# Two-layer streaming encoder on one core: the forget gates of the second projection computed with stationary weights, ahead of its first piece

## The chip, the core and the metric

The kernel runs on one core of a Trainium2 chip. A core has a matrix engine (TensorE; PE in the profile, PEld its weight loads), VectorE (DVE), ScalarE (ACT), GpSimd (POOL) and SyncE (SP), which run their own instruction streams and meet by semaphores. The on-chip memory is SBUF; TensorE writes into the banks of PSUM. DMA queues move data between the chip's main memory and SBUF. The metric is the time of one execution on the device in microseconds; a run of the kernel before takes 3768.91 us.

## The reference

One inference step of a two-layer encoder, for 1024 new prompt frames and 8 x 16 sample frames that continue cached streams. Layer 1 is differential attention and a squared-ReLU MLP. Then the residual stream is projected once to shared keys, values and log forget gates; layer 2 is attention with these and another MLP. What the change touches is the projection:

```
kvf = rmsnorm(h, norm_kv) @ w_kvf
bk, bv, fl = jnp.split(kvf, [B_QK, 2 * B_QK], axis=-1)
...
blogf = jax.nn.log_sigmoid(fl.astype(jnp.float32) + b_f.astype(jnp.float32)).astype(x.dtype)
```

D_MODEL is 1024, B_QK 1024, and fl has 16 columns, one for each head. So w_kvf has 1024 rows and 2064 columns.

## The kernel before

The program is a row of stages on one core: first projection (qkv), prompt and sample attention (pa, da), MLP (m0), second projection (kv), attention again (pb, db), MLP (m1). Each stage is a block that all engines enter together.

`project_phase` is used for both projections. The 1152 rows (1024 prompt, 128 sample) lie transposed in SBUF as `xt_hi` and `xt_lo`, eight tiles of 128 features (`KT`) by 1152 rows; in the trace of the second projection they are `b_xt_hi` and `b_xt_lo`. Every factor is held as the sum of a high part in the rounded type fp32r and a low part, the remainder, and a product is three matmuls: high by high, high by low, low by high (`product`, lines 144 to 146). The output columns are cut into six pieces of 512: two of keys, two of values, two of queries for layer 2. For every piece PE goes over nine groups of 128 rows (`RT`); a group is 8 x 3 = 24 products with 128 rows of x stationary and 512 columns of weights moving, into one of three banks (`acc`). VectorE empties a bank into `out_rows` (two slots, `ob`), times the row's norm factor `rstd` (line 360), and ScalarE's DMA queue stores it.

The weights of a piece come in four parts of two feature tiles. SP loads a part into `raw` (two slots; part n waits for the low part n-2), VectorE multiplies it by the norm's gain (`scale`, line 347), ScalarE copies the high part (`weight_high`, line 438), GpSimd subtracts to get the low part (line 240), and PE waits for it in group 0. From the second piece on this happens during the piece before, at every second group.

The forget gates ride along. Their 16 weight columns are loaded into `f_raw` behind the first two weight parts (line 215), scaled on VectorE behind the second part (line 404), and split by GpSimd into `f_hi` and `f_lo` ahead of the first low part (lines 234, 236). In piece 1, PE follows each of the nine groups with `forget_products(r)`: 8 x 3 products with the same rows of x stationary and 16 columns moving, into `f_acc`, 128 rows by 9 by 16. After piece 1, `forget_values` turns them into the log of a sigmoid: 14 steps on VectorE of 128 x 144 elements, an Exp and a Ln on ScalarE, and two stores.

Of the kernel before, what the change touches and what calls it, by code (L numbers as in the profile page):

```python
# [7 lines left out]
F32 = mybir.dt.float32  # L8
F32R = mybir.dt.float32r
ALU = mybir.AluOpType  # L10
# [3 lines left out]
P = 128  # L14
# [138 lines left out]
def project_phase(nc, core, tag, pieces, gains, first=None, forget=None):  # L153
# [4 lines left out]
    with ExitStack() as ctx:  # L158
# [24 lines left out]
        if forget:  # L183
            w_f, b_f, f_prompt, f_sample = forget
            fraw = sb("f_raw", [P, KT, 16])
            fhi, flo = sb("f_hi", [P, KT, 16], F32R), sb("f_lo", [P, KT, 16], F32R)
            fb = sb("f_bias", [P, 16])
            z, e, u, t, m = (sb(f"f_{x}", [P, RT, 16]) for x in "zeutm")
            facc = ps("f_acc", [P, RT, 16])
            s_fl, s_fs, s_fw, s_fm, s_fv, s_fa, s_fo = (sem(x) for x in ("fl", "fs", "fw", "fm", "fv", "fa", "fo"))  # L190
        block = ctx.enter_context(nc.Block())
        NW = PARTS * len(pieces)

# [1 line left out]
        def _(sp):  # L195
# [8 lines left out]
            if first:  # L204
                sp.dma_start(core.h[:, 0, :], rows_of(*core.x, 0)).then_inc(s_row[0], 16)
                sp.dma_start(core.const[:], table).then_inc(s_c, 16)
                load(0)
                load(1)
                for r in range(1, 3):
                    sp.dma_start(core.h[:, r, :], rows_of(*core.x, r)).then_inc(s_row[r], 16)  # L210
            else:
                load(0)
                load(1)
            if forget:
                sp.dma_start(fraw[:], w_f.rearrange("(k p) n -> p k n", p=P)).then_inc(s_fl, 16)
                sp.dma_start(fb[:], b_f.partition_broadcast(P)).then_inc(s_fl, 16)
            for n in range(2, NW):
                load(n)
                if first and n + 1 < RT:
# [10 lines left out]
        @block.gpsimd  # L230
        def _(pool):
            if forget:
                pool.wait_ge(s_fs, 1)
                pool.tensor_copy(fhi[:], fraw[:]).then_inc(s_fw, 1)
                pool.wait_ge(s_fw, 1)
                pool.tensor_tensor(flo[:], fraw[:], fhi[:].bitcast(F32), ALU.subtract).then_inc(s_fw, 1)
            for n in range(NW):
                k, slot = n % PARTS * KP, n // PARTS % 2
                pool.wait_ge(s_whi, n + 1)
                pool.tensor_tensor(wlo[:, slot, k:k + KP, :], raw[:, n % 2], whi[:, slot, k:k + KP, :].bitcast(F32),  # L240
                                   ALU.subtract).then_inc(s_wlo, 1)

        @block.tensor
        def _(pe):
# [7 lines left out]
                                           core.ident)  # L252
                    ins.then_inc(s_tp, 1)

            def forget_products(r):
                if r == 0:
                    pe.wait_ge(s_fw, 2)
                for k in range(KT):
                    x = [v[:, k, r * P:(r + 1) * P] for v in (core.xt_hi, core.xt_lo)]
                    ins = product(pe, facc[:, r, :], x, (fhi[:, k, :], flo[:, k, :]), k == 0, k == KT - 1)  # L260
                if r == RT - 1:
                    ins.then_inc(s_fm, 1)

            if first:
                pe.wait_ge(s_c, 16)
                turn(0)
            n = 0
            for i in range(len(pieces)):
                for r in range(RT):
# [11 lines left out]
                                      k == 0, k == KT - 1)  # L281
                    ins.then_inc(s_mm, 1)
                    n += 1
                    if forget and i == 1:
                        forget_products(r)

        @block.vector
        def _(dve):
            rotations = [0]

            def forget_values():

                dve.wait_ge(s_fm, 1)
                dve.tensor_tensor(z[:], facc[:], rstd[:].unsqueeze(2).to_broadcast([P, RT, 16]),
                                  ALU.mult).then_inc(s_fv, 1)
                dve.wait_ge(s_fv, 1)
                dve.tensor_tensor(z[:], z[:], fb[:].unsqueeze(1).to_broadcast([P, RT, 16]),
                                  ALU.add).then_inc(s_fv, 1)
                dve.wait_ge(s_fv, 2)
# [97 lines left out]
            if first:  # L397
                gained(0)
            else:
                for n in range(PARTS):  # L400
                    scale(n)
                    if forget and n == 1:
                        dve.wait_ge(s_fl, 32)
                        dve.tensor_tensor(fraw[:], fraw[:], gcol[:, 0, :].unsqueeze(2).to_broadcast([P, KT, 16]),
                                          ALU.mult).then_inc(s_fs, 1)
            for i, (_, _, do, _, _) in enumerate(pieces):
                for r in range(RT):
                    if first and i == 0:
# [7 lines left out]
                    if first and i <= 1 and (i or r):  # L416
                        n = i * RT + r - 1
                        out_rows(n, n % RT, pieces[n // RT][2])
                    if not first or i > 1:
# [9 lines left out]
        def _(act):  # L429
# [46 lines left out]
            for i in range(len(pieces)):  # L476
                for r in range(RT):
# [12 lines left out]
                    else:  # L490
# [6 lines left out]
                if forget and i == 1:  # L497
                    forget_values()
# [1359 lines left out]
```

## Time and profile before

| | |
|---|---|
| median of three runs | 3768.91 us (3765.61 to 3772.4) |
| span of the profiled execution | 3766.4 us |
| PE busy in it | 3446.6 us, 22922 matmuls |
| VectorE, ScalarE, GpSimd busy | 1698.1, 1075.9, 478.4 us |
| second projection, first load issued to last bank emptied | 1819.36 to 2170.1 us |
| granted TensorE clock, mean | 0.962 of full speed |

The span runs from the first to the last instruction. A line of the trace has its start in microseconds from there, its length, engine, line of the kernel, operation, and output tile `<-` input tiles; in square brackets stands how long the engine had been idle before it and what released it. The length of a matmul is that of its passage through the pipeline; matmuls overlap, and what one costs PE is the distance between two starts.

### The profile page before, as it was taken

What the parts mean: (1) busy time and instruction counts of PE and PEld (TensorE: products, weight loads), DVE (VectorE), ACT (ScalarE), POOL (GpSimd) and SP (SyncE); (2) the same over time, 40 slices, a digit from 0 to 9 for tenths busy, and PEclk for the clock granted to TensorE, in tenths of its full rate; (3) what the DMA queues carried; (4) which work ended last, traced back from release to release, by engine and by line L of the source; (5) the groups of instructions that cost most, each with busy time, mean ns of one, the idle gap of its engine ahead of it and who ended that gap; (6) DMA issues with size and microseconds to landing.
All of it is one profiled execution on the core that took longest, in us unless ns stands there. A gap on an engine that the chain in (4) does not pass through costs nothing. (4 is left out here: it accounts for less than half of the span.)

```text
span 3766.4 us, 59284 instructions
## 1 busy us (share of the span) xinstructions
PE 3446.6 (92%) x22922; PEld 2971.8 (79%) x22922; DVE 1698.1 (45%) x2822; ACT 1075.9 (29%) x2054; POOL 478.4 (13%) x188
## 2 busy tenths in 40 slices
PE   8998887887999999999799978868978999999998
PEld 6886776766899999998588867755657899999997
DVE  5423886445444444444212166643432544444445
ACT  3002664433321111112200056642332212221112
POOL 2110000002111111111212100000002111111110
PEclk9999999998999999999889989988999999999999
DMA  4224443973011111110212153427763111111111
GB/s 151 94 83 93 96 94 136 336 275 124 30 38 45 45 45 45 33 45 12 71 59 93 60 100 79 90 57 237 277 225 107 34 45 45 39 39 45 45 50 51
DMA packets 286683, 344.89 MB, mean 92 GB/s; under 512 B 157312, under 2 KB 206496, under 8 KB 286560
## 3 DMA queue, kind: packets, MB, share of 16 engines
q1 hardware_dynamic: 266448, 303.98, 26.1%
q10 hardware_dynamic: 17824, 31.02, 2.3%
q0 software_dynamic: 2304, 8.39, 0.7%
q8 instruction: 76, 1.25, 0.1%
q14 instruction: 31, 0.25, 0.0%
HBM read 299.36 MB, written 43.98 MB: 91 GB/s over the span
## 5 line engine op out<-in xcount | busy, mean ns | idle before, releaser
L879 DVE SCALAR_TENSOR_TENSOR h_rows<-m_dn,m_factor,h_rows 128x512 f32<-128x512 f32 x576 | 429.0, 750 | 313.3 <-PE m_dn L146 313.3
L144 PE MATMUL m_dn<-m_wa,m_wb 128*128 128x512 f32 x1152 | 449.9, 391 | 0.5 <-DVE h_rows L879 0.2
L146 PE MATMUL m_dn<-m_wa,m_wb 128*128 128x512 f32 x1152 | 449.4, 390 | 0.0
L145 PE MATMUL m_dn<-m_wa,m_wb 128*128 128x512 f32 x1152 | 449.3, 390 | 0.0
L863 DVE TENSOR_TENSOR m_rows<-m_rows 128x384 f32<-128x384 f32 x192 | 165.5, 862 | 455.8 <-ACT m_rows L754 455.8
L144 PE MATMUL m_up<-b_xt_hi,m_wa 128*128 128x384 f32 x768 | 258.7, 337 | 7.4 <-DVE m_wb L869 4.5
L144 PE MATMUL m_up<-c_xt_hi,m_wa 128*128 128x384 f32 x768 | 257.7, 336 | 7.4 <-DVE m_wb L869 4.5
L146 PE MATMUL m_up<-b_xt_hi,m_wa 128*128 128x384 f32 x768 | 258.2, 336 | 0.0
L145 PE MATMUL m_up<-b_xt_lo,m_wa 128*128 128x384 f32 x768 | 258.0, 336 | 0.0
L146 PE MATMUL m_up<-c_xt_hi,m_wa 128*128 128x384 f32 x768 | 257.3, 335 | 0.0
L145 PE MATMUL m_up<-c_xt_lo,m_wa 128*128 128x384 f32 x768 | 257.2, 335 | 0.0
L144 PEld LDWEIGHTS m_dn<-m_wa,m_wb 128*128 128x128 f32 x1152 | 216.7, 188 | 46.3 <-DVE h_rows L879 2.2
L146 PEld LDWEIGHTS m_dn<-m_wa,m_wb 128*128 128x128 f32 x1152 | 216.5, 188 | 45.3
L145 PEld LDWEIGHTS m_dn<-m_wa,m_wb 128*128 128x128 f32 x1152 | 216.6, 188 | 44.1
L608 POOL TENSOR_TENSOR m_wa<-m_up_raw,m_wa 128x2048 fp32r<-128x2048 f32 x32 | 148.2, 4632 | 744.5 <-ACT m_wa L744 744.5
L749 ACT ACTIVATE m_wa<-m_dn_raw 128x2048 fp32r<-128x2048 f32 x32 | 61.4, 1919 | 632.3 <-PE m_dn L146 632.3
L610 POOL TENSOR_TENSOR m_wa<-m_dn_raw,m_wa 128x2048 fp32r<-128x2048 f32 x32 | 147.1, 4598 | 643.5 <-ACT m_wa L749 643.5
L754 ACT ACTIVATE m_rows<-m_up 128x384 f32<-128x384 f32 x192 | 94.4, 492 | 412.4 <-PE m_up L146 412.4
L144 PE MATMUL kv_acc<-kv_w_hi,b_xt_hi 128*128 128x512 f32 x432 | 176.1, 408 | 16.6 <-POOL kv_w_lo L240 16.6
L145 PE MATMUL kv_acc<-kv_w_lo,b_xt_hi 128*128 128x512 f32 x432 | 174.8, 405 | 0.0
L146 PE MATMUL kv_acc<-kv_w_hi,b_xt_lo 128*128 128x512 f32 x432 | 174.3, 404 | 0.0
L144 PE MATMUL qkv_acc<-qkv_w_hi,a_xt_hi 128*128 128x512 f32 x432 | 170.9, 396 | 3.3 <-POOL qkv_w_lo L240 3.3
(315 smaller groups left out, 6850.9 us busy)
## 6 DMA issues: line engine op xcount, KB each, us to landing
da_k_tiles<-in_cache_a_k SPq DMA_DIRECT2D x64, 512.0 KB, 5.8
da_v_tiles<-in_cache_a_v SPq DMA_DIRECT2D x64, 512.0 KB, 5.3
m_up_raw<-in_w_up SPq DMA_DIRECT2D x32, 1024.0 KB, 5.3
m_dn_raw<-in_w_down SPq DMA_DIRECT2D x32, 1024.0 KB, 4.9
db_k_tiles<-in_cache_b_k SPq DMA_DIRECT2D x64, 512.0 KB, 5.2
db_v_tiles<-in_cache_b_v SPq DMA_DIRECT2D x64, 512.0 KB, 4.5
qkv_w_raw<-in_w_qkv_a SPq DMA_DIRECT2D x24, 512.0 KB, 3.9
m_rows<-o_scratch SPq DMA_DIRECT2D x18, 512.0 KB, 3.6
```

Source lines behind the costliest of these rows:

```text
L144: pe.matmul(out, lh, rh, start=start, stop=False)
L145: pe.matmul(out, lh, rl, start=False, stop=False)
L146: return pe.matmul(out, ll, rh, start=False, stop=stop)
L608: pool.tensor_tensor(up_lo, up_raw[:], up_hi.bitcast(F32), ALU.subtract).then_inc(s_ul, 1)
L610: pool.tensor_tensor(dn_lo, dn_raw[:], dn_hi.bitcast(F32), ALU.subtract).then_inc(s_dl, 1)
L749: act.activation(dn_hi, dn_raw[:], ACT.Copy).then_inc(s_dh, 1)
L754: act.activation(rl[:, n % 2, :], ups[n % 3][:, 0:GW], ACT.Relu).then_inc(s_ue, 1)
L863: dve.tensor_tensor(rq[:, n % 2, :], rl[:, n % 2, :], rl[:, n % 2, :], ALU.mult).then_inc(s_rq, 1)
L879: dve.scalar_tensor_tensor(hc, dns[n % 3], r2[:, r:r + 1], hc, ALU.mult, ALU.add).then_inc(s_de, 1)
```

## The change

The forget gates are computed the other way round. The weights are the stationary side: `f_parts` is a tile of 8 x 128 columns, zeroed by GpSimd at the stage's start, of which columns 0 to 15 of each feature tile take the high part of the weights, 16 to 31 the low part. The rows of x move, in three stretches of 384 rows (`FG`): 3 x 8 x 2 = 48 products (high and low part of x), into three PSUM banks `fT`, where partitions 0 to 31 then hold high and low gate sums of all rows. They stand ahead of the first piece. VectorE copies the 32 partitions to SBUF (into the space of `ob`, and the last 128 rows into `f_tail`), and behind the first row group of piece 0 PE turns them back with nine transposes of 32 x 128 into `f_acc`, 9 x 32 columns. VectorE holds the first store of piece 0 until that is done. `forget_values` stands behind the third group of piece 0 instead of behind piece 1, and has two more steps, since the two halves are scaled apart and added. The raw gate weights are now the first load of the stage, and VectorE scales them ahead of the first weight part; the bias has a semaphore of its own.

```
             else:
+                if forget:
+                    sp.dma_start(fraw[:], w_f.rearrange("(k p) n -> p k n", p=P)).then_inc(s_fl, 16)
                 load(0)
                 load(1)
             if forget:
-                sp.dma_start(fraw[:], w_f.rearrange("(k p) n -> p k n", p=P)).then_inc(s_fl, 16)
-                sp.dma_start(fb[:], b_f.partition_broadcast(P)).then_inc(s_fl, 16)
+                sp.dma_start(fb[:], b_f.partition_broadcast(P)).then_inc(s_fbias, 16)
...
             if forget:
+                pool.memset(fw[:].bitcast(F32), 0.0).then_inc(s_fw, 1)
                 pool.wait_ge(s_fs, 1)
-                pool.tensor_copy(fhi[:], fraw[:]).then_inc(s_fw, 1)
                 pool.wait_ge(s_fw, 1)
-                pool.tensor_tensor(flo[:], fraw[:], fhi[:].bitcast(F32), ALU.subtract).then_inc(s_fw, 1)
+                pool.tensor_copy(fw[:, :, 0:16], fraw[:]).then_inc(s_fw, 1)
+                pool.wait_ge(s_fw, 2)
+                pool.tensor_tensor(fw[:, :, 16:32], fraw[:], fw[:, :, 0:16].bitcast(F32), ALU.subtract).then_inc(s_fw, 1)
...
-            def forget_products(r):
-                if r == 0:
-                    pe.wait_ge(s_fw, 2)
-                for k in range(KT):
-                    x = [v[:, k, r * P:(r + 1) * P] for v in (core.xt_hi, core.xt_lo)]
-                    ins = product(pe, facc[:, r, :], x, (fhi[:, k, :], flo[:, k, :]), k == 0, k == KT - 1)
-                if r == RT - 1:
+            def forget_products():
+                pe.wait_ge(s_fw, 3)
+                for g in range(3):
+                    for k in range(KT):
+                        for x in (core.xt_hi, core.xt_lo):
+                            ins = pe.matmul(fT[:, g, 0:FG], fw[:, k, :], x[:, k, g * FG:(g + 1) * FG],
+                                            start=k == 0 and x is core.xt_hi, stop=k == KT - 1 and x is core.xt_lo)
                     ins.then_inc(s_fm, 1)
+
+            def forget_back():
+                pe.wait_ge(s_fr, 3)
+                for r in range(RT):
+                    src = frow[:, r * P:(r + 1) * P] if r < RT - 1 else ftail[:]
+                    ins = pe.transpose(facc[:, r, :], src, core.ident[0:32, 0:32])
+                ins.then_inc(s_fb, 1)
...
+            if forget:
+                forget_products()
...
-                    if forget and i == 1:
-                        forget_products(r)
+                    if forget and n == 1:
+                        forget_back()
...
+                if forget:
+                    dve.wait_ge(s_fl, 16)
+                    dve.tensor_tensor(fraw[:], fraw[:], gcol[:, 0, :].unsqueeze(2).to_broadcast([P, KT, 16]),
+                                      ALU.mult).then_inc(s_fs, 1)
                 for n in range(PARTS):
                     scale(n)
...
+                if forget:
+                    for g in range(3):
+                        dve.wait_ge(s_fm, g + 1)
+                        w = min(FG, SEQ - g * FG)
+                        ins = dve.tensor_copy(frow[:, g * FG:g * FG + w], fT[0:32, g, 0:w])
+                        if w < FG:
+                            ins = dve.tensor_copy(ftail[:], fT[0:32, g, w:FG])
+                        ins.then_inc(s_fr, 1)
...
+                    if forget and i == 0 and r == 0:
+                        dve.wait_ge(s_fb, 1)
                     if not first or i > 1:
                         out_rows(i * RT + r, r, do)
+                    if forget and i == 0 and r == 2:
+                        forget_values()
...
-                if forget and i == 1:
-                    forget_values()
```

PE before, in piece 1 of the second projection: the last products of a row group and the first forget products behind them (`kv_acc` is the bank of the wide products, `kv_f_acc` that of the gates).

```order
L144 MATMUL kv_acc<-kv_w_hi,b_xt_hi 128x512
L145 MATMUL kv_acc<-kv_w_lo,b_xt_hi 128x512
L146 MATMUL kv_acc<-kv_w_hi,b_xt_lo 128x512
L144 MATMUL kv_f_acc<-kv_f_hi,b_xt_hi 128x16
L145 MATMUL kv_f_acc<-kv_f_lo,b_xt_hi 128x16
L146 MATMUL kv_f_acc<-kv_f_hi,b_xt_lo 128x16
```

PE after the change, at the start of the stage: first the products of the gates (two of the 48), then the first row group of piece 0 (three of its 24), then the transposes.

```order
L268 MATMUL kv_f_T<-b_xt_hi,kv_f_parts 128x384
L268 MATMUL kv_f_T<-b_xt_lo,kv_f_parts 128x384
...
L144 MATMUL kv_acc<-kv_w_hi,b_xt_hi 128x512
L145 MATMUL kv_acc<-kv_w_lo,b_xt_hi 128x512
L146 MATMUL kv_acc<-kv_w_hi,b_xt_lo 128x512
...
L276 MATMUL kv_f_acc<-const_sb,kv_out_rows 128x32 x8
L276 MATMUL kv_f_acc<-const_sb,kv_f_tail 128x32
```

What moved: 216 products of 16 columns have left piece 1, and its groups follow each other directly; 48 products of 384 columns stand ahead of everything, and nine transposes between the first two groups.

VectorE before, at the start of the stage: the weight parts are scaled two instructions a part, with the gate weights behind the second.

```order
L347 TENSOR_SCALAR kv_w_raw<-kv_w_raw,gain_columns 128x512 x4
L404 TENSOR_TENSOR kv_f_raw<-kv_f_raw,gain_columns 128x128
L347 TENSOR_SCALAR kv_w_raw<-kv_w_raw,gain_columns 128x512 x4
L360 TENSOR_SCALAR kv_out_rows<-kv_acc,row_factor 128x512
L347 TENSOR_SCALAR kv_w_raw<-kv_w_raw,gain_columns 128x512 x2
```

VectorE after the change, at the same place.

```order
L424 TENSOR_TENSOR kv_f_raw<-kv_f_raw,gain_columns 128x128
L369 TENSOR_SCALAR kv_w_raw<-kv_w_raw,gain_columns 128x512 x8
L432 COPY kv_out_rows<-kv_f_T 32x384 x2
L432 COPY kv_out_rows<-kv_f_T 32x256
L434 COPY kv_f_tail<-kv_f_T 32x128
L382 TENSOR_SCALAR kv_out_rows<-kv_acc,row_factor 128x512
L369 TENSOR_SCALAR kv_w_raw<-kv_w_raw,gain_columns 128x512 x2
L382 TENSOR_SCALAR kv_out_rows<-kv_acc,row_factor 128x512 x2
L311 TENSOR_TENSOR kv_f_u<-kv_f_acc,row_factor 128x144
```

What moved: the gate weights stand ahead of the first part, four copies stand between the fourth part and the first store, and the block of gate values begins behind the third store.

## Rows read from the trace of the kernel before

**Rows 1.** The page: span, and busy time, share and instructions of PE.
```profile
span 3766.4 us, 59284 instructions
PE 3446.6 (92%) x22922; PEld 2971.8 (79%) x22922; DVE 1698.1 (45%) x2822; ACT 1075.9 (29%) x2054; POOL 478.4 (13%) x188
```

**Rows 2.** VectorE in order of time (start, length): banks emptied from piece 1 on.
```profile
1894.29 0.75 DVE L360 TENSOR_SCALAR kv_out_rows<-kv_acc,row_factor 128x512 f32<-128x512 f32 x1 [4.69 <-PE kv_acc L146]
1904.03 0.75 DVE L360 TENSOR_SCALAR kv_out_rows<-kv_acc,row_factor 128x512 f32<-128x512 f32 x1 [8.20 <-PE kv_acc L146]
1913.80 0.75 DVE L360 TENSOR_SCALAR kv_out_rows<-kv_acc,row_factor 128x512 f32<-128x512 f32 x1 [9.02 <-PE kv_acc L146]
1921.94 0.75 DVE L360 TENSOR_SCALAR kv_out_rows<-kv_acc,row_factor 128x512 f32<-128x512 f32 x1 [6.61 <-PE kv_acc L146]
...
1969.17 0.75 DVE L360 TENSOR_SCALAR kv_out_rows<-kv_acc,row_factor 128x512 f32<-128x512 f32 x1 [9.03 <-PE kv_acc L146]
1978.95 0.75 DVE L360 TENSOR_SCALAR kv_out_rows<-kv_acc,row_factor 128x512 f32<-128x512 f32 x1 [0.83 <-PE kv_acc L146]
...
2169.35 0.75 DVE L360 TENSOR_SCALAR kv_out_rows<-kv_acc,row_factor 128x512 f32<-128x512 f32 x1 [4.69 <-PE kv_acc L146]
```

**Rows 3.** PE in order of time: first forget product, and the wide product behind 24.
```profile
1894.09 0.17 PE L144 MATMUL kv_f_acc<-kv_f_hi,b_xt_hi 128*128 128x16 f32 x1
...
1896.68 0.48 PE L144 MATMUL kv_acc<-kv_w_hi,b_xt_hi 128*128 128x512 f32 x1
```

**Rows 4.** Stretches: length, busy time and count by engine, granted clock, DMA share, GB/s.
```profile
1894.10:1896.68 2.58, 2.58 (x25) 2.58 (x24) 1.54 (x3) 0.82 (x1) 0.00 (x0) 1.00 0.27 102
1896.68:1900.83 4.15, 4.15 (x13) 3.26 (x13) 0.00 (x0) 0.24 (x1) 2.38 (x1) 0.60 0.12 18
...
1798.50:1814.00 15.50, 10.15 (x54) 7.58 (x53) 8.90 (x20) 6.11 (x14) 0.00 (x0) 1.00 0.00 0
...
1841.26:1846.30 5.04, 5.04 (x12) 3.97 (x13) 1.54 (x3) 0.50 (x1) 0.00 (x0) 0.50 0.41 134
```

**Rows 5.** All engines in order of time at the start of the second projection.
```profile
1819.36 0.89 SPq L201 DMA_DIRECT2D kv_w_raw<-in_w_kvf  x2
1820.30 0.46 SPq L215 DMA_DIRECT2D kv_f_raw<-in_w_kvf  x1
...
1823.25 0.88 DVE L347 TENSOR_SCALAR kv_w_raw<-kv_w_raw,gain_columns 128x512 f32<-128x512 f32 x2 [4.82 <-DMA kv_w_raw<-in_w_kvf]
1824.16 1.06 ACT L438 ACTIVATE kv_w_hi<-kv_w_raw 128x1024 fp32r<-128x1024 f32 x1 [6.46 <-DVE kv_w_raw L347]
...
1825.53 0.28 DVE L404 TENSOR_TENSOR kv_f_raw<-kv_f_raw,gain_columns 128x128 f32<-128x128 f32 x1
...
1826.67 4.65 POOL L240 TENSOR_TENSOR kv_w_lo<-kv_w_raw,kv_w_hi 128x1024 fp32r<-128x1024 f32 x2
...
1829.05 0.79 PE L144 MATMUL kv_acc<-kv_w_hi,b_xt_hi 128*128 128x512 f32 x1 [11.98 <-POOL kv_w_lo L240]
...
1837.07 0.79 PE L144 MATMUL kv_acc<-kv_w_hi,b_xt_hi 128*128 128x512 f32 x1 [3.32 <-POOL kv_w_lo L240]
...
1841.26 0.79 PE L144 MATMUL kv_acc<-kv_w_hi,b_xt_hi 128*128 128x512 f32 x1 [1.27 <-POOL kv_w_lo L240]
```

**Rows 6.** DMA issues: count, KB each, median us from issue to landing.
```profile
kv_f_raw<-in_w_kvf SPq DMA_DIRECT2D x1, 64.0 KB, 4.7
...
pb_logf<-out_bf_p SPq DMA_DIRECT2D x1, 64.0 KB, 2.3
```

**Rows 7.** PE in order of time in the MLP: two products of 384 columns in a row.
```profile
1500.09 0.33 PE L144 MATMUL m_up<-b_xt_hi,m_wa 128*128 128x384 f32 x1
1500.26 0.33 PE L145 MATMUL m_up<-b_xt_lo,m_wa 128*128 128x384 f32 x1
```

**Rows 8.** The chain that ended last: a set of eight transposes in the MLP.
```profile
2884.12 0.87 PE m_turn L620 x8
```

**Rows 9.** Groups by line and form: VectorE's copy of 384 columns out of PSUM.
```profile
L1235 DVE COPY pb_wT<-pb_t 128x384 f32<-128x384 f32 x24 | 13.4, 557 | 16.1 <-PE pb_t L1145 15.6
```

More of the change, by code:

```diff
@@ L185, in project_phase @@
             fraw = sb("f_raw", [P, KT, 16])
-            fhi, flo = sb("f_hi", [P, KT, 16], F32R), sb("f_lo", [P, KT, 16], F32R)
+            FG = ROWS // 3
+            fw = sb("f_parts", [P, KT, P], F32R)
+            frow = ob[:].rearrange("p a b -> p (a b)")[0:32, :]
+            ftail = sb("f_tail", [32, P])
             fb = sb("f_bias", [P, 16])
             z, e, u, t, m = (sb(f"f_{x}", [P, RT, 16]) for x in "zeutm")
-            facc = ps("f_acc", [P, RT, 16])
-            s_fl, s_fs, s_fw, s_fm, s_fv, s_fa, s_fo = (sem(x) for x in ("fl", "fs", "fw", "fm", "fv", "fa", "fo"))
+            fT = ps("f_T", [P, 3, HALF])
+            facc = ps("f_acc", [P, RT, 32])
+            s_fl, s_fbias, s_fs, s_fw, s_fm, s_fr, s_fb, s_fv, s_fa, s_fo = (
+                sem(x) for x in ("fl", "fbias", "fs", "fw", "fm", "frow", "fback", "fv", "fa", "fo"))
         block = ctx.enter_context(nc.Block())
@@ L291, in forget_values @@
             def forget_values():
-                dve.wait_ge(s_fm, 1)
-                dve.tensor_tensor(z[:], facc[:], rstd[:].unsqueeze(2).to_broadcast([P, RT, 16]),
-                                  ALU.mult).then_inc(s_fv, 1)
+                dve.wait_ge(s_fb, 1)
+                dve.tensor_tensor(u[:], facc[:, :, 16:32], rstd[:].unsqueeze(2).to_broadcast([P, RT, 16]),
+                                  ALU.mult).then_inc(s_fr, 1)
+                dve.tensor_tensor(z[:], facc[:, :, 0:16], rstd[:].unsqueeze(2).to_broadcast([P, RT, 16]),
+                                  ALU.mult).then_inc(s_fr, 1)
+                dve.wait_ge(s_fr, 5)
+                dve.tensor_tensor(z[:], z[:], u[:], ALU.add).then_inc(s_fv, 1)
                 dve.wait_ge(s_fv, 1)
+                dve.wait_ge(s_fbias, 16)
                 dve.tensor_tensor(z[:], z[:], fb[:].unsqueeze(1).to_broadcast([P, RT, 16]),
@@ L399, in _ @@
             else:
+                if forget:
+                    dve.wait_ge(s_fl, 16)
+                    dve.tensor_tensor(fraw[:], fraw[:], gcol[:, 0, :].unsqueeze(2).to_broadcast([P, KT, 16]),
+                                      ALU.mult).then_inc(s_fs, 1)
                 for n in range(PARTS):
                     scale(n)
[L402 to L405, printed above, removed]
+                if forget:
[6 more added lines that the diff above has]
+                        ins.then_inc(s_fr, 1)
             for i, (_, _, do, _, _) in enumerate(pieces):
@@ L418, in _ @@
                         out_rows(n, n % RT, pieces[n // RT][2])
+                    if forget and i == 0 and r == 0:
+                        dve.wait_ge(s_fb, 1)
                     if not first or i > 1:
                         out_rows(i * RT + r, r, do)
+                    if forget and i == 0 and r == 2:
+                        forget_values()
                     if first and i == 1 and r == RT - 1:
                         out_rows(i * RT + r, r, do)
-                if forget and i == 1:
-                    forget_values()
             if first:
@@ L496, in _ @@
                         store(n)
-                if forget and i == 1:
-                    forget_values()
+                    if forget and i == 0 and r == 2:
+                        forget_values()
             if first:
```

## The prediction

> **What bounds the kernel now.** I read the page first: the span is 3766.4 us and PE is busy for 92% of it [rows 1], so an edit pays where it takes work off PE or closes a hole in it. I then looked at how long one row group of the second projection takes. VectorE empties a bank as soon as PE has finished it, so the starts of those instructions (line 360) are a clock on PE [rows 2]. From 1978.95 to 2169.35 there are 35 groups in 190.40 us: 5.44 us each, 0.227 us for each of 24 products. In piece 1, where each group is followed by 24 forget products, the nine groups from 1894.29 to 1978.95 take 84.66 us, or 9.41 us each. That stretch has no hole in PE, so what is taken out of it comes off the end.
>
> The rows inside one group show why. The 24 forget products start at 1894.09 and the next wide product at 1896.68 [rows 3]: 0.108 us each, though they stream only 16 columns. Then comes a second cost: while they run, the granted clock is 1.00, and in the 4.15 us behind them it is 0.60 [rows 4], mostly the lower of the two levels (1.2 and 2.4 GHz). A group with that dip takes 9.74 us (1894.29 to 1904.03), one without it 8.14 us (1913.80 to 1921.94) [rows 2].
>
> The last place to look is the start of the stage, where the products are put. PE has nothing to do for 11.98 us before 1829.05, and then waits for weights three times, until 1829.05, 1837.07 and 1841.26 [rows 5]. The part that arrives last sets when piece 0 gets going.
>
> **Part 1, what is removed from piece 1.** 84.66 us less nine groups of 5.44 (48.96) is 35.7 us. It divides into 9 x 2.70 (8.14 less 5.44) = 24.3 us for the products, and 11.4 us of lost clock, that is some seven dips of 1.6 us (9.74 less 8.14). All of this lies on PE's path. I take the whole: in pieces 2 to 5, with the same weight passes and no forget products, no group exceeds 5.44 on the mean. **Minus 35.7 us**; the lower bound is 24.3, if the dips had some other cause.
>
> **Part 2, the 48 products at the head.** Their nearest row is the 384-column product of the MLP, which is issued every 0.173 us (1500.09 and 1500.26) [rows 7]: 8.3 us at the full clock. PE comes out of idleness and starts at half (the first wide products here are issued every 0.42 us, twelve in the 5.04 us of the 0.50 row [rows 4]), which makes it 0.32 us each. When can they start? The raw gate weights now head SP's queue, at 1819.36. Alone they should need 2.3 us, as the 64 KB read of the log gates does; behind two weight parts they needed 4.7 [rows 6]. The nearer case is the one without a queue ahead: landed at 1821.7. VectorE's multiply and GpSimd's two steps took from 1825.53 to 1826.67 [rows 5], 1.14 us, so PE starts at 1822.9 (up to 1825.2). GpSimd's new memset of 128x1024 is hidden ahead of this: a two-input pass over such a tile takes 2.33 (4.65 for two [rows 5]), and from 1819.4 that bounds it at 1821.7. With 5 us at half (15 products) and 33 at full, the products end at 1833.6; all at full 1831.2; all at half and late 1840.6.
>
> Against what? The first two parts of the weights are ready by then and take 12 x 0.227 = 2.7 us, to 1836.3. The third part came at 1837.07 and the fourth at 1841.26. So the 48 products lie wholly beside the weights' arrival and **cost 0**; if that cover were gone they would cost 8 to 15 us.
>
> **Part 3, the weight chain at the start.** Two shifts in opposite directions. The raw gates ahead of the first load cost it their issue, 0.46 us [rows 5], and their share of the transfer; I allow 0.3. On the other side GpSimd no longer does the gate weights between the high part and the low part of the first weights: ScalarE's high part was ready at 1824.16 + 1.06 = 1825.2, GpSimd began only at 1826.67 [rows 5]. Now it begins at about 1826.0. Each later load waits for a low part, so the chain as a whole comes 0.7 us sooner and the fourth part at 1840.6 rather than 1841.26. Were the raw gates as slow as 4.7 us, VectorE would scale the first part at 1824.4 rather than 1823.25, and the chain would be 0.2 us later than before instead.
>
> **Part 4, turning back.** Nine transposes follow the first group. Sets of eight took 0.87 us on the chain [rows 8], 0.109 each: 0.98 us for nine. I expect them to wait for nothing: VectorE's copies out of fT (three, the 128x384 copy takes 0.557 [rows 9]) come behind the fourth scaling, around 1838 to 1839, or 1841 with GpSimd beside them, while PE reaches this place only behind the fourth weight part, at 1842 or later. VectorE waits for the transposes before the first store of piece 0; behind it stands the next scaling, needed 40 us later.
>
> **Part 5, the clock at this place.** Before, twelve products from 1841.26 ran at half until 1846.30 [rows 4, 5]. Now PE has been busy since 1823, but has an empty gap of some 2.8 us (1837.8 to 1840.6) ahead of the fourth part. The gap of 3.32 us before 1837.07 [rows 5] ended at half; in the 15.5 us at the end of the MLP, with shorter gaps and two sets of eight transposes, the clock stayed at 1.00 [rows 4]. 2.8 is nearer to the first, so I take half for 5 us: six products (2.6), nine transposes (2.0), one product, and five more at full: 12 products done at 1846.7, against 1846.30 before: **plus 0.4 us**. At full throughout it is 3.70 us, done at 1844.3: minus 2.0.
>
> A rule speaks against these transposes. The Trainium skill, page "TensorE: Matmul & The Clock Gate", section "Part 4: PE-mode transpose", says that the full clock does not engage for transposes, since they do not count as PE work in the same way. By it another dip would follow in the second group; the 15.5 us with transposes in between at a clock of 1.00 [rows 4] speak against that for short sets.
>
> **Part 6, the values moved to piece 0.** In piece 1 the block on VectorE lay between 1969.92 (1969.17 + 0.75) and 0.83 us before 1978.95 [rows 2], at most 8.2 us with its waits for ScalarE; two more steps of 0.3 make it 8.8. PE meanwhile has three banks, 16.3 us of work, so it costs nothing; without that cover, the excess. The next scaling is delayed by the same, and is wanted some 30 us later. The two output DMAs only move ahead, behind nothing that waits.
>
> **Sum.** -35.7 + 0 + 0.4 = -35.3 us: the profiled span would be 3731.1. The median of the three runs, 3768.91, lies 2.5 us above this span (launch and end, and the spread of 3765.61 to 3772.4), so the time is **3733.6 us**. With full clock in part 5 it is 3731.2.
>
> **Rivals.** *Late and cold*: the raw gates land slowly or PE does not get its full clock from these products. They end at 1838.3 to 1840.6, 18 products at half follow (7.7), then six, and the transposes: 1850.6 to 1853, and the next six to some 1852 to 1855, against 1846.30. Loss 6 to 9: **3739 to 3742 us**. For it: PE starts cold, and 4.7 us was measured for this load. Against: a stream of 384 columns is dense work.
>
> *A dip behind the transposes*, by the mechanism weighed in part 5: one more dip of 1.6 us in group 1, **3735.2 us**. For it: the narrow products of piece 1 did that seven times of nine. Against: the row at 1.00.
>
> *The dips stay*: if they belong to the weight passes of piece 1 and not to the narrow products, only 24.3 are saved, **3745 us**. Against: pieces 2 to 5 have those passes and no such loss.
>
> *Slower*: the clock stays low. Each product at half costs 0.19 us; if the interrupted first group left PE at half for pieces 0 and 1 (17 groups, 408 products), that is +79 against -36, **3812 us**. It decides from 185 products at half in a row, some 79 us; the longest dense stretch at half that I saw lasted 5.04 us [rows 4].
>
> *No gain*: the order of the instructions doesn't come out, or the next stage starts no sooner because something other than this stage ends last. Its first loads read what this stage stores, so I see nothing of the kind: **3768 us**.
>
> **How the numbers follow.** Main case 0.78 (3728 to 3737: full or half clock in part 5, and the spread of the runs), dip behind the transposes 0.06, late and cold 0.09, dips stay 0.03, no gain 0.02, slower 0.02. The range takes in the main case, the dip and most of late and cold: 3728 to 3741. A difference under 0.2% (7.5 us) can't be told from none here. Faster 0.96, same 0.02, slower 0.02.
>
> **What would show it.** In the profile after, the line 360 instruction (382 there) should start every 5.44 us through piece 1, with a clock of 1.00; the kv_f_T products should lie between about 1823 and 1834, with PE still waiting for the third and fourth weight parts afterwards; the transposes should wait for no copy. If PE no longer waits for the fourth part, part 2 is wrong; if groups of 7 us and more remain in piece 1, part 1 is; if the transposes wait for VectorE, part 4 is.

## The result and the profile after

The changed kernel takes **3733.28 us** in the median of four runs (3728.38 to 3736.79), against 3768.68 us before (3765.61 to 3772.4): a ratio of 0.9908, with a 95% interval of 0.9896 to 0.992. The forecast was 3733.6 us. That the two agree within 0.4 us is luck, since the four runs alone spread over 8.4 us; what can be compared is the stage, below.

The page's first lines answer to [rows 1]: busy time and instructions of each engine.

```profile
span 3726.7 us, 58976 instructions
PE 3414.8 (92%) x22763; PEld 2946.4 (79%) x22763; DVE 1699.5 (46%) x2828; ACT 1075.4 (29%) x2054; POOL 479.7 (13%) x189
```

PE has 159 matmuls fewer: 216 went, 48 products and nine transposes came. The span is 39.7 us shorter, more than the 35.4 between the medians. To see what belongs to the change, cut the span where the stage begins (its first load issued, 1819.36 before [rows 5] and 1812.56 now) and where its last bank begins to be emptied (2169.35 [rows 2] and 2126.37): 6.8 us lie ahead of the stage, where nothing was changed, **36.2 us in it** (349.99 against 313.81), and -3.3 behind it. In all the profiles below, the stages ahead vary by 7.8 us and those behind by 6.4 without order. So I compare kernels by the length of the stage, cut in this way, and not by the times of whole runs. It too varies, and there is one profile of each kernel: GpSimd's pass over the fourth weight part begins 19.04 us after the first load here, but 18.73 in e4 (1834.77 less 1816.04) and 19.20 in e6 (1838.52 less 1819.32), though the loads, the scalings and the splits are the same in all three. A difference of the stage under some 0.6 us can therefore not be told from none.

VectorE in order of time, line 382 (360 before, [rows 2]): the first and last step of the gate values, and banks emptied.

```profile
1849.60 0.30 DVE L311 TENSOR_TENSOR kv_f_u<-kv_f_acc,row_factor 128x144 f32<-128x144 f32 x1
1856.20 0.31 DVE L342 TENSOR_TENSOR kv_f_z<-kv_f_z,kv_f_t 128x144 f32<-128x144 f32 x1
1857.22 0.75 DVE L382 TENSOR_SCALAR kv_out_rows<-kv_acc,row_factor 128x512 f32<-128x512 f32 x1
1859.81 0.75 DVE L382 TENSOR_SCALAR kv_out_rows<-kv_acc,row_factor 128x512 f32<-128x512 f32 x1 [1.84 <-PE kv_acc L146]
...
1887.01 0.75 DVE L382 TENSOR_SCALAR kv_out_rows<-kv_acc,row_factor 128x512 f32<-128x512 f32 x1 [4.69 <-PE kv_acc L146]
...
1935.97 0.75 DVE L382 TENSOR_SCALAR kv_out_rows<-kv_acc,row_factor 128x512 f32<-128x512 f32 x1 [4.69 <-PE kv_acc L146]
2126.37 0.75 DVE L382 TENSOR_SCALAR kv_out_rows<-kv_acc,row_factor 128x512 f32<-128x512 f32 x1 [4.69 <-PE kv_acc L146]
```

From 1887.01 to 1935.97 piece 1 takes 48.96 us, nine times 5.44, where it took 84.66. The pieces behind take 190.40 us, as before. Up to 1887.01 the stage is 0.48 us shorter than before (74.45 against 74.93 from the first load).

All engines at the start of the stage, in order of time, answering to [rows 5].

```profile
1812.56 0.38 SPq L218 DMA_DIRECT2D kv_f_raw<-in_w_kvf  x1
...
1816.12 0.69 PE L268 MATMUL kv_f_T<-b_xt_hi,kv_f_parts 128*128 128x384 f32 x1 [5.90 <-POOL kv_f_parts L244]
1819.22 4.80 POOL L248 TENSOR_TENSOR kv_w_lo<-kv_w_raw,kv_w_hi 128x1024 fp32r<-128x1024 f32 x2 [3.16 <-ACT kv_w_hi L470]
...
1827.36 2.38 POOL L248 TENSOR_TENSOR kv_w_lo<-kv_w_raw,kv_w_hi 128x1024 fp32r<-128x1024 f32 x1 [3.35 <-ACT kv_w_hi L470]
1827.71 2.72 DVE L369 TENSOR_SCALAR kv_w_raw<-kv_w_raw,gain_columns 128x512 f32<-128x512 f32 x2 [1.52 <-DMA kv_w_raw<-in_w_kvf]
1829.80 0.50 PE L144 MATMUL kv_acc<-kv_w_hi,b_xt_hi 128*128 128x512 f32 x1 [0.30 <-POOL kv_w_lo L248]
1830.35 1.33 DVE L432 COPY kv_out_rows<-kv_f_T 32x384 f32<-32x384 f32 x3
...
1833.99 0.63 PE L144 MATMUL kv_acc<-kv_w_hi,b_xt_hi 128*128 128x512 f32 x1 [2.53 <-POOL kv_w_lo L248]
1836.68 1.06 PE L276 MATMUL kv_f_acc<-const_sb,kv_out_rows 32*128 32x32 f32 x8
1837.56 0.24 PE L276 MATMUL kv_f_acc<-const_sb,kv_f_tail 32*128 32x32 f32 x1
1837.73 0.51 PE L144 MATMUL kv_acc<-kv_w_hi,b_xt_hi 128*128 128x512 f32 x1
```

Two waits for weights are left: 0.30 us for the third part and 2.53 us for the fourth. The transposes wait for nothing; the copies were done by 1831.9.

Stretches of PE, columns as in [rows 4]: the first 14 products of the gates, those that follow, the products and transposes behind the fourth part, and what follows the transposes, up to and through piece 1.

```profile
1816.10:1820.45 4.35, 4.33 (x14) 4.33 (x14) 1.76 (x4) 2.06 (x2) 1.23 (x1) 0.50 0.42 149
1820.60:1826.50 5.90, 5.90 (x36) 5.90 (x35) 0.88 (x2) 0.27 (x1) 3.42 (x2) 1.00 0.50 149
1834.20:1837.60 3.40, 3.40 (x15) 2.37 (x14) 0.00 (x0) 0.00 (x0) 0.00 (x0) 0.50 0.50 154
1837.73:1883.00 45.27, 45.27 (x202) 37.50 (x201) 15.09 (x33) 7.46 (x8) 9.58 (x4) 1.00 0.30 95
1887.01:1935.97 48.96, 48.96 (x217) 40.54 (x216) 9.91 (x18) 4.24 (x4) 9.59 (x4) 1.00 0.28 92
```

The clock is at its lower level twice, at the very start and for 3.4 us behind the wait for the fourth part, and at its upper level from 1837.73 on, right behind the transposes.

### The profile page after: what moved, and what is told of

It is laid out like the page before. It is cut to its first block and busy times, and to the rows that moved or that the text cites. A ratio compares the mean times of both kernels' runs of the same rounds, so it can differ in the third digit from the quotient of the medians.

```text
span 3726.7 us, 58976 instructions
## 1 busy us (share of the span) xinstructions
PE 3414.8 (92%) x22763; PEld 2946.4 (79%) x22763; DVE 1699.5 (46%) x2828; ACT 1075.4 (29%) x2054; POOL 479.7 (13%) x189
```

## Experiments

Three questions were open though the time agreed. Does the lost clock of piece 1 belong to the narrow products, or to the place? What do form (wide instead of narrow) and place (the head instead of piece 1) each bring? And what sets the clock behind the fourth part: the gap, the transposes, or the idle columns of the stationary tile? The table gives the length of the stage (us) and, for kernels timed in several rounds, the ratio to the runs of the kernel before that were timed with them (median 3767.02 us for e1 to e4, 3768.83 for e7).

| kernel | stage | time, us (runs) | ratio to before |
|---|---|---|---|
| before | 349.99 | 3768.68 (4) | |
| after | 313.81 | 3733.28 (4) | 0.9908 [0.9896, 0.992] |
| e1_one_left | 314.8 | 3732.09 (4) | 0.9909 [0.9893, 0.9926] |
| e2_together | 358.8 | 3775.38 (10) | 1.0026 [1.0016, 1.0035] |
| e3_narrow_head | 350.5 | 3768.92 (10) | 1.0005 [0.9995, 1.0014] |
| e4_wide_late | 322.0 | 3742.28 (4) | 0.994 [0.9923, 0.9956] |
| e5_twice | 317.4 | 3733.02 (1) | |
| e6_fill | 312.6 | 3733.22 (1) | |
| e7_fill_order | 312.0 | 3732.43 (4) | 0.9901 [0.9884, 0.9917] |
| e9_back_thrice | 317.9 | 3729.52 (1) | |
| e10_fill_thrice | 313.6 | 3725.57 (1) | |
| e11_no_padding | 315.5 | 3736.7 (1) | |

### One narrow product a group (against before)

```
-                for k in range(KT):
-                    x = [v[:, k, r * P:(r + 1) * P] for v in (core.xt_hi, core.xt_lo)]
-                    ins = product(pe, facc[:, r, :], x, (fhi[:, k, :], flo[:, k, :]), k == 0, k == KT - 1)
+                ins = pe.matmul(facc[:, r, :], core.xt_hi[:, 0, r * P:(r + 1) * P], fhi[:, 0, :],
+                                start=True, stop=True)
```

> The kernel before, with one of the 24 forget products of each row group left (216 become 9), so its gates are computed from the first feature tile alone. S is the second projection's length in the profile, from the issue of its first load to the start of the last bank's emptying: 349.99 us before, 313.81 after the change. Theory (the 24 narrow products cost 2.70 us a group, and the clock falls because of them): both go, S = 314.3 + 9 x 0.11 to 0.25 = 315 to 317, groups of piece 1 at 5.5 to 5.7 us, time about 3735 us. Rival (the clock falls because of the weight passes beside piece 1): some seven dips of 1.6 us stay, S about 327, time about 3746.

VectorE, line 358 here: banks of piece 1 emptied.

```profile
1896.20 0.75 DVE L358 TENSOR_SCALAR kv_out_rows<-kv_acc,row_factor 128x512 f32<-128x512 f32 x1 [4.06 <-PE kv_acc L146]
1901.80 0.75 DVE L358 TENSOR_SCALAR kv_out_rows<-kv_acc,row_factor 128x512 f32<-128x512 f32 x1 [4.85 <-PE kv_acc L146]
...
1935.40 0.75 DVE L358 TENSOR_SCALAR kv_out_rows<-kv_acc,row_factor 128x512 f32<-128x512 f32 x1 [4.85 <-PE kv_acc L146]
```

Every group takes 5.60 us and none shows a dip, with the weight passes of piece 1 as they were. Nine groups take 50.4 us: 34.3 of the 35.7 us went with 207 of the 216 products, and the nine that are left cost 0.16 each, 1.4 in all. So the whole 35.7 us, time and lost clock, is due to the narrow products; the rival "the dips stay" falls. The stage, 314.8 us, is only 1.0 longer than after the change: there the gates cost the path next to nothing.

### All narrow products in one stretch behind piece 1 (against before)

```
-                    if forget and i == 1:
-                        forget_products(r)
...
+                if forget and i == 1:
+                    for r in range(RT):
+                        forget_products(r)
```

> The kernel before, with its 216 narrow products in one stretch behind piece 1 instead of 24 behind each group. Theory (they themselves bring the clock down): they start at 0.108 us each and soon run at the lower clock, where a 128-column weight load takes 0.33 us in the trace instead of 0.19, so about 0.21 us a product: some 43 us and a recovery of 1 to 2 us, S about 359, time about 3778, though the groups of piece 1 are clean at 5.44. Rival (the dips belong to the weight passes): the stretch runs at the full clock in 23.4 us, the dips stay with piece 1, S about 349 and time as before, 3768. If neither pulls the clock down once they are apart: S 337.7, 3756.

Stretches: the first products of the block, and the others.

```profile
1933.80:1936.80 3.00, 3.00 (x28) 2.95 (x26) 0.75 (x1) 1.28 (x1) 0.00 (x0) 1.00 0.23 87
1936.80:1976.60 39.80, 39.80 (x192) 39.80 (x191) 0.00 (x0) 0.00 (x0) 0.00 (x0) 0.51 0.00 1
```

The first 28 run at the upper level; then the clock falls and stays at the lower for 39.8 us, though PE is never idle. Alone with their kind the narrow products cost about twice as much, 0.21 us each, and the stage is 8.8 us longer than before. In the old kernel the clock fell behind seven of the nine sets, and the wide group that followed brought it back each time. Each narrow product has a weight load of its own (191 loads beside 192 products in the second row); whether the load sets the price of 0.107 and 0.21 us no run here separates.

### The narrow products at the head (against before)

```
+            if forget:
+                for r in range(RT):
+                    forget_products(r)
             n = 0
...
-                    if forget and i == 1:
-                        forget_products(r)
```

> The kernel before, with its 216 narrow products ahead of piece 0: the new place, the old form. It tells what the place alone is worth. Theory (narrow products don't raise the clock): starting at half they stay there, 216 x 0.21 = 46 us from 7.4 us after the stage's start to 53, far beyond the cover of the weights, which ends at 21.9; then 30 products with half of them at the lower clock, about 9 us, against 26.9 for that point before: +35, which eats the 35.7 taken from piece 1. S about 350, time about 3768. Rival (the clock rises under them as under wide ones): 25 us, point reached at 39 to 40, S about 327, time about 3746.

The stretch that holds them:

```profile
1823.80:1869.80 46.00, 46.00 (x216) 46.00 (x216) 3.67 (x4) 2.11 (x2) 9.22 (x4) 0.50 0.15 46
```

PE comes cold and the narrow products never raise the clock: 46.0 us, 0.213 each. The first bank is emptied 62.2 us after the first load instead of 24.9, and the whole gain of piece 1 is eaten (350.5 against 349.99). The place alone is worth nothing with the old form.

### The wide products behind piece 1 (against after)

```
-            frow = ob[:].rearrange("p a b -> p (a b)")[0:32, :]
+            frow = sb("f_rows", [32, SEQ])
...
-            if forget:
-                forget_products()
             n = 0
...
-                    if forget and n == 1:
-                        forget_back()
+                    if forget and n == 2 * RT:
+                        forget_products()
+                    if forget and n == 2 * RT + 1:
+                        forget_back()
```

VectorE's copies stand behind the last store of piece 1 and the values behind the third of piece 2; the first store waits for nothing.

> The changed kernel with its 48 products of 384 columns behind piece 1 instead of ahead of piece 0, the transposes one group later, the values behind the third group of piece 2: the new form in the old place, with a tile of its own for the rows. It tells what the form alone is worth. Theory: nothing covers the 48 products there, 48 x 0.173 = 8.3 us at full clock, and piece 0 starts cold as in the kernel before (about +0.5): S about 322.5, time about 3742. Rival (the products of the changed kernel were not hidden at the head either): S stays at about 314 and the time at 3733.

The tile kv_f_T: count, shortest, median and longest in ns, first and last start.

```profile
L268 PE MATMUL kv_f_T<-b_xt_hi,kv_f_parts x24: 333/334/339, 1932.7 to 1940.7; 128*128 128x384 f32 x24
L268 PE MATMUL kv_f_T<-b_xt_lo,kv_f_parts x24: 334/334/346, 1932.9 to 1940.9; 128*128 128x384 f32 x24
```

The 48 lie on the path and at the full clock, 0.173 us each, 8.3 in all. The stage is 28.0 us shorter than before and 8.2 longer than after. That divides the 36.2, in this order (first the form, then the place): **28.0 us come from the form, 8.2 from the place**. The form holds two things, the sides exchanged and both parts of the weights in one stationary tile. With high by high, high by low and low by high as products of their own there would be 72, or 12.5 us at 0.173 each (an estimate; not run), so most of the 28.0 is the exchange.

### The products twice (against after)

```
-                for g in range(3):
+                for g in (0, 1, 2, 0, 1, 2):
...
-                        dve.wait_ge(s_fm, g + 1)
+                        dve.wait_ge(s_fm, g + 4)
```

> The changed kernel with its 48 products at the head issued twice (96, the second pass overwrites the first). S of the changed kernel is 313.81 us. Theory (they lie beside the weights' arrival, with 7.4 us of slack up to the fourth part): the second pass takes 8.3 us, to 22.3 us after the stage's start; then the 24 products of group 0 follow without a wait, 5.4 us, to 27.8 against 24.0: S about 317.5, and the clock at full from then on. Rival (no cover): S about 322.

PE's waits in the stage for weights, in total, times, longest: this is the only one.

```profile
PE kv_f_T L268 <- POOL kv_f_parts L244: 5.8, 1, 5.8
```

A second set of 8.3 us lengthens the stage by 3.6, and PE no longer waits for a weight part. So the first set is hidden wholly, and the cover had 4.7 us left. Only 2.83 of these were waits (0.30 and 2.53); most of the rest is the half clock behind the fourth part, which this kernel doesn't have, for its PE has no gap there.

### A third of the products in each gap (e6), and the loads in the old order (e7)

e6, against after: the first stretch of 384 rows stays at the head, the second and third stand ahead of PE's waits for the third and fourth weight part.

```
-            def forget_products():
+            def forget_products(stretches):
                 pe.wait_ge(s_fw, 3)
-                for g in range(3):
+                for g in stretches:
...
-                forget_products()
+                forget_products((0,))
...
+                        if forget and n == 0 and k in (2 * KP, 3 * KP):
+                            forget_products((k // KP - 1,))
```

> The changed kernel with its three stretches of 16 products spread: the first at the head, the second ahead of the third weight part, the third ahead of the fourth, so that PE's empty gap of 2.5 us there is filled with work that has to be done anyway. Theory (the half clock behind the fourth part comes from that gap): no gap over 1.6 us is left, the six products and the transposes run at full clock, S 1.2 us shorter, about 312.6. Rival (the clock there has another cause): half clock behind the fourth part as before, S 313.8 or more.

PE in order of time, where it waits for the third part and where it begins on the fourth:

```profile
1836.72 0.50 PE L144 MATMUL kv_acc<-kv_w_hi,b_xt_hi 128*128 128x512 f32 x1 [1.19 <-POOL kv_w_lo L248]
...
1841.02 0.45 PE L144 MATMUL kv_acc<-kv_w_hi,b_xt_hi 128*128 128x512 f32 x1
```

The stretch behind the fourth part:

```profile
1840.60:1844.00 3.40, 3.40 (x22) 2.62 (x21) 1.30 (x4) 0.00 (x0) 0.32 (x1) 1.00 0.48 157
```

With no gap ahead of the fourth part the clock stays at 1.00, and the stage is 1.2 us shorter: the gap of 2.53 us is what brought the half clock. The other profiles agree. In the changed kernel, e4, e9 and e11, PE waits 2.53 us for the fourth part, and within 0.9 us behind it the clock is at half; in e5, e6, e7 and e10 there is no wait at this place, and the clock stays at 1.00. In e4 no transposes follow, so they aren't the cause. Its products behind the fourth part, which came at 1837.16:

```profile
1838.00:1841.40 3.40, 3.40 (x10) 2.63 (x9) 1.54 (x3) 0.38 (x1) 0.00 (x0) 0.50 0.56 186
```

e7 adds to e6 the raw gate weights behind the first weight part on SP, and their scaling behind the first part on VectorE.

```
-                if forget:
-                    sp.dma_start(fraw[:], w_f.rearrange("(k p) n -> p k n", p=P)).then_inc(s_fl, 16)
                 load(0)
+                if forget:
+                    sp.dma_start(fraw[:], w_f.rearrange("(k p) n -> p k n", p=P)).then_inc(s_fl, 16)
```

> A version meant to beat both: the changed kernel with the three stretches spread as in the filled one, and the raw gate weights loaded and scaled behind the first weight part instead of ahead of it. Theory: the first weight part lands 0.8 us sooner, GpSimd's gate steps still end before the high part's low half is wanted, and the chain of four parts is 0.6 us shorter; with the filled gap S is about 312.0, time 1.8 us below the changed kernel, 3731.5. Rival: the gate steps on GpSimd now sit between the first high and low part as in the kernel before, and the chain gains nothing: S about 312.6.

VectorE's scaling of the second part, and GpSimd's first low part beside it:

```profile
1825.96 3.00 DVE L371 TENSOR_SCALAR kv_w_raw<-kv_w_raw,gain_columns 128x512 f32<-128x512 f32 x2 [0.72 <-DMA kv_w_raw<-in_w_kvf]
...
1826.21 2.46 POOL L248 TENSOR_TENSOR kv_w_lo<-kv_w_raw,kv_w_hi 128x1024 fp32r<-128x1024 f32 x1
```

The first low part begins 5.84 us after the first load instead of 6.66, but the second scaling now runs beside it and takes 3.00 us instead of 0.88. The stage is 0.6 us shorter still, which is no more than one profile differs from the next. Against the changed kernel it is 1.8 us in all, and the times (3732.43 and 3733.28) can't tell it from nothing.

### The transposes thrice, at half clock (e9) and at full (e10)

```
-                for r in range(RT):
+                for r in 3 * list(range(RT)):
                     src = frow[:, r * P:(r + 1) * P] if r < RT - 1 else ftail[:]
```

e9 is this against after; e10 the same against e6, where the transposes start at the full clock.

> The changed kernel with its nine transposes issued three times in a row (27). Theory (a transpose costs 0.11 us and a short set doesn't lower the clock): 18 more cost 2.0 us, S about 315.8, the second group clean. By the rule that transposes don't count as work for the clock: 27 of them, some 3 us, bring a dip as 24 narrow products did, 1.6 us more, S about 317.4, with half clock in the second or third group.

> The kernel with the three stretches spread (S 312.6, full clock when the transposes begin) with its nine transposes issued three times in a row (27, some 2.9 us). In the changed kernel with 27 transposes the clock was at half when they began and came back 10 us later; here they begin at full. If transposes don't count as work for the clock, a dip follows them as it followed 24 narrow products (1.6 us and more): 18 x 0.107 + 1.6 = 3.5, S about 316.1, half clock in the second group. If they only fail to raise it: S about 314.5, second group at 1.00.

e9, PE in order of time: two of the three sets, and the first product behind them that is issued at the full clock again.

```profile
1837.70 1.06 PE L276 MATMUL kv_f_acc<-const_sb,kv_out_rows 32*128 32x32 f32 x8
...
1838.68 1.04 PE L276 MATMUL kv_f_acc<-const_sb,kv_out_rows 32*128 32x32 f32 x8
...
1845.57 0.44 PE L146 MATMUL kv_acc<-kv_w_hi,b_xt_lo 128*128 128x512 f32 x1
```

e9, two stretches: the transposes, and all of the half clock behind the fourth part.

```profile
1838.00:1841.00 3.00, 3.00 (x28) 2.94 (x27) 0.18 (x1) 0.00 (x0) 0.00 (x0) 0.50 0.01 5
1835.45:1845.60 10.15, 10.15 (x45) 8.09 (x44) 1.54 (x3) 1.06 (x1) 2.07 (x1) 0.50 0.23 78
```

e10, two stretches: the 27 transposes, and the group behind.

```profile
1835.87:1837.60 1.73, 1.73 (x28) 1.73 (x27) 0.00 (x0) 0.00 (x0) 0.00 (x0) 1.00 0.72 263
1837.66:1843.30 5.64, 5.64 (x27) 4.65 (x26) 1.54 (x3) 1.06 (x1) 2.40 (x1) 1.00 0.12 46
```

Started at full, 27 transposes cost 0.064 us each and leave the clock at 1.00, in themselves and behind (stage 313.6, 1.0 over e6). Started at half they cost 0.107 each, and the clock came back only at 1845.6, after 10.2 us at half against 3.4; the stage is 4.1 us longer, of which the 18 extra transposes are 1.9. So transposes did not lower the clock here. But 27 of them took only 1.73 us, and the 24 narrow products behind which the clock fell took 2.58 [rows 4]: that a longer run of transposes would leave it alone is not shown.

The rule weighed in part 5 (the Trainium skill, page "TensorE: Matmul & The Clock Gate", section "Part 4: PE-mode transpose") says that the full clock does not engage for them: e9 is in keeping with it, 27 transposes and 0.50, and e10 does not show the dip that I drew from it.

### A stationary tile of 32 columns (against after)

```
-                fw = sb("f_parts", [P, KT, P], F32R)
+                fw = sb("f_parts", [P, KT, 32], F32R)
...
-                            ins = pe.matmul(fT[:, g, 0:FG], fw[:, k, :], x[:, k, g * FG:(g + 1) * FG],
+                            ins = pe.matmul(fT[0:32, g, 0:FG], fw[:, k, :], x[:, k, g * FG:(g + 1) * FG],
```

> The changed kernel without the 96 zero columns: the stationary tile is 128 x 32, out into 32 partitions. It tells whether it is the stream of 384 columns or the width of the loaded tile that brings the clock up under these products. If the stream: the clock rises some 4 us after the first product, they end some 10.5 us after it, S about 313.8. If the width: they stay at half, 48 x 0.32 = 15.4 us, the third and fourth weight part are there when PE comes to them, and the first group starts at half: S about 316.

Stretches: the first and the following products of the gates, and PE behind the fourth part.

```profile
1820.55:1825.60 5.05, 5.05 (x16) 2.74 (x17) 1.76 (x4) 2.11 (x2) 1.80 (x1) 0.50 0.37 130
1826.00:1831.00 5.00, 5.00 (x31) 3.10 (x30) 0.88 (x2) 0.24 (x1) 2.61 (x2) 1.00 0.57 163
1839.40:1846.20 6.80, 6.80 (x24) 5.03 (x23) 1.54 (x3) 1.06 (x1) 1.63 (x1) 0.50 0.35 117
```

Without the 96 zero columns the clock rises all the same, about 5 us into the stream. What raised it is the stream of 384 columns, not the width of the stationary tile. The stage is 1.7 us longer because the half clock behind the fourth part lasted 6.8 us instead of 3.4, with the same transposes in it: 3.4 us more at half is 1.7 us of work lost. So such a stretch can differ by 3.4 us between two kernels whose code at this place is the same, and e9's 10.2 alone doesn't show that transposes hold the clock down. That stays open.

## Why the prediction was right, point by point

**Part 1 (minus 35.7)** measured minus 35.70: 84.66 to 48.96. The working and its cause both hold; e1 shows that the clock belonged to it, which the prediction had only argued from pieces 2 to 5.

**Part 2 (0).** The products began 3.56 us after the first load (predicted 3.54) and ended at 14.0 (predicted 14.2), with 4.35 us at half (predicted 5). PE waited for the third and fourth part afterwards, so they were hidden. e5 gives the cover that was left, 4.7 us, and e4 the price without it, 8.2, the lower end of the 8 to 15.

**Part 3 (chain 0.7 sooner).** The first low part did begin 0.65 us sooner: 6.66 after the first load instead of 7.31. But the fourth part came 21.43 after it, against 21.90 before and 21.24 predicted: 0.47 sooner. The 0.19 that is missing lies within what one profile differs from the next (18.73 to 19.20 for the start of GpSimd's fourth pass, above). In these two profiles it went in GpSimd's passes: 4.80 us for the first two instead of 4.65 [rows 5], and 2.38 for the third instead of 2.34.

It did not go in VectorE's scaling of the fourth part, though this took 2.72 us against 1.68 before and 0.88 without company [rows 5]. GpSimd's pass over the third part and this scaling, before:

```profile
1834.67 2.34 POOL L240 TENSOR_TENSOR kv_w_lo<-kv_w_raw,kv_w_hi 128x1024 fp32r<-128x1024 f32 x1 [3.35 <-ACT kv_w_hi L438]
1836.01 1.68 DVE L347 TENSOR_SCALAR kv_w_raw<-kv_w_raw,gain_columns 128x512 f32<-128x512 f32 x2 [2.50 <-DMA kv_w_raw<-in_w_kvf]
```

The same two in e7:

```profile
1834.34 2.41 POOL L248 TENSOR_TENSOR kv_w_lo<-kv_w_raw,kv_w_hi 128x1024 fp32r<-128x1024 f32 x1 [1.85 <-ACT kv_w_hi L472]
1835.98 1.45 DVE L371 TENSOR_SCALAR kv_w_raw<-kv_w_raw,gain_columns 128x512 f32<-128x512 f32 x2 [2.81 <-DMA kv_w_raw<-in_w_kvf]
```

The scaling began 0.35 us into the pass after the change, 1.34 before and 1.64 in e7, and ended 0.69, 0.68 and 0.68 us behind the pass. So in these profiles GpSimd's pass sets its end, whenever its data land, and the fourth part reached PE 4.19 us behind the third, before the change and after it.

The Trainium skill, page "SBUF — State Buffer", section "SBUF: two separate sides", says that VectorE and GpSimd share a pair of ports, and that of a GpSimd instruction and a VectorE one in a two-port mode or with two inputs in SBUF, the one that starts first holds the pair for its whole length while the other is blocked. The ends right behind the pass agree in kind, though no run here shows the mode of this scaling or separates ports from another cause.

**Part 4 (2.0 at half, no wait).** No wait: right. The nine took 1.05 us, nearly all of it at half the clock; the step that failed is their price. [rows 8] is a set of 128 x 128 transposes at the full clock:

```profile
2884.12:2884.99 0.87, 0.87 (x9) 0.87 (x8) 0.69 (x1) 0.40 (x1) 0.00 (x0) 1.00 0.00 0
L620 PE MATMUL m_turn<-const_sb,m_rows x288: 270/272/476, 862.4 to 2964.0; 128*128 128x128 f32 x144
```

The nine have 32 columns and cost 0.064 at full (e10) and 0.107 at half (e9). So doubling for the half clock was right in kind, and the row was of the wrong form.

**Part 5 (plus 0.4).** The gap was 2.53 us and the clock fell, as forecast, and e6 shows that the gap is the cause. The half clock lasted 3.4 us, not 5. The twelve products took 5.22 us from the fourth part, predicted 6.1 (1840.6 to 1846.7); nearly all of the difference is the transposes. The second bank of piece 0, before and after:

```profile
1850.77 0.75 DVE L360 TENSOR_SCALAR kv_out_rows<-kv_acc,row_factor 128x512 f32<-128x512 f32 x1 [5.00 <-PE kv_acc L146]
...
1843.49 0.75 DVE L382 TENSOR_SCALAR kv_out_rows<-kv_acc,row_factor 128x512 f32<-128x512 f32 x1 [4.10 <-PE kv_acc L146]
```

It is emptied 9.51 us behind the fourth part before and 9.50 after: this place cost nothing, where I had it 1.1 longer (6.1 against 5.04). With 0.2 less from the chain than in part 3, the start came out at minus 0.48 instead of plus 0.4. Two mis-sized terms in opposite directions leave 0.9 us, well inside the spread of the runs.

**Part 6 (0).** The block took 6.9 us on VectorE (8.8 allowed). It held back one bank, emptied at 1857.22 with no idle time ahead, and by 1859.81 VectorE waited for PE again. PE did not notice: three banks are enough.

**Rivals.** "Late and cold" did not come: the raw gates landed in about 2.3 us. "A dip behind the transposes" did not, at 1.00 from 1837.73 on. "The dips stay" is refuted by e1. "The clock stays low" did not happen for wide products, but e2 and e3 show that the mechanism exists for narrow ones: 39.8 and 46.0 us at half with PE never idle. I had put that danger on the wrong instructions.

## What to carry to other kernels

When a matmul streams few columns, its price is not its columns: here 216 products of 16 columns cost 24.3 us at the full clock and took another 11.4 from the wide work around them. Turn such a product so that the long side streams; with both parts of the weights in one tile that was worth 28.0 of 36.2 us, and putting the result where PE waits for data was worth the remaining 8.2, while moving the narrow form there was worth nothing. Judge an edit of a microsecond or two by the length of its own stage between two fixed events, since the stages around it vary by several microseconds; below some 0.6 us one profile of each kernel doesn't decide, and a stretch at half clock that happens to last longer is worth more than that.

## What the runs showed of the hardware that I had not expected

- Narrow products (16 columns) in a row pull the granted clock to half with PE fully busy and hold it there; one costs 0.107 us at full and 0.213 at half.
- Transposes of 32 columns cost 0.107 us at half and 0.064 at full, and 27 of them in 1.73 us did not lower a full clock.
- The half clock behind a gap of 2.53 us lasted 3.4 us in the changed kernel and in e4, 6.8 in e11 and 10.2 in e9; the code at this place is the same in the changed kernel and e11. With gaps of 1.46, 0.68 and 1.19 us in the same stretch (e6) the clock stayed at 1.00.
- A scaling of 0.88 us on VectorE took 1.45 to 3.00 us beside a two-input pass of GpSimd: it ended 0.3 us behind the pass in e7's second scaling, and 0.7 behind it in the fourth scalings compared above, however far into the pass it began.
